# Neighbourhood attention: the scores of a pair of heads computed one pair of units further ahead on TensorE

### Which function is being tuned?

```python
def neighbourhood_attention(q, k, v, k_ctx, v_ctx, rpb):   # per block of 16 query columns, 32 key columns
    s_loc = jnp.einsum('brnqhd,brinjhd->bhrnqij', qg, kg).astype(jnp.float32) * scale + bias[None]
    s_loc = jnp.where(col_ok[:, :, None, :], s_loc, -jnp.inf)
    s_loc = s_loc.reshape(B, H, rows, ncb, NA_QC, kh * NA_KC)
    s_ctx = jnp.einsum('brnqhd,bmhd->bhrnqm', qg, k_ctx).astype(jnp.float32) * scale
    p = jax.nn.softmax(jnp.concatenate([s_loc, s_ctx], axis=-1), axis=-1).astype(v.dtype)
    ...
    o = jnp.einsum('bhrnqij,brinjhd->brnqhd', p_loc, vg) + jnp.einsum('bhrnqm,bmhd->brnqhd', p_ctx, v_ctx)
```

### What was edited?

Only the order of PE's instructions in neighbourhood attention changes. Before, the scores of units u and u + 1 were issued at step u of the units, for even u, after a wait for the exponential of unit u - 3. Now step 0 issues the scores of units 0 to 3, and each later even step u those of units u + 2 and u + 3, after a wait for the exponential of unit u - 1. The scores still come first in their step, ahead of the multiplication with V and of the turning. Step 1's projection, in the first layer, now stands behind four units' scores where it stood behind two.

```diff
                             score(u, 0)
                             score(u, 1)
-                        elif u < U and u % 2 == 0:
-                            if u >= 4:
-                                pe.wait_ge(a_p, ub + (u - 2))
-                            for part in range(2):
-                                for x in range(2):
-                                    score(u + x, part)
+                        elif kind == NA and u % 2 == 0:
+                            for first in (0, 2) if u == 0 else (u + 2,):
+                                if first >= U:
+                                    continue
+                                if first >= 4:
+                                    pe.wait_ge(a_p, ub + (first - 2))
+                                for part in range(2):
+                                    for x in range(2):
+                                        score(first + x, part)
                         if u == 1 and kind == NA and ZN[l] == 4:
```

### What does the profiler show before the change?

How to read it: one execution, slowest core, us unless ns; L and a number is a source line. 1 busy time by engine, 2 the same in 40 slices (tenths; PEclk the granted TensorE clock), 3 DMA queues, 4 the chain that set the end, 5 groups by cost and what they waited for, 6 DMA issues and landing times.

```text
span 5059.1 us, 40815 instructions
## 1 busy us (share of the span) xinstructions
PE 4318.7 (85%) x12169; PEld 2041.5 (40%) x12169; DVE 3303.8 (65%) x8021; ACT 1230.8 (24%) x3178; POOL 1482.3 (29%) x1365
## 2 busy tenths in 40 slices
PE   7979999979888888877799998878978888788876
PEld 3545555434333333333344443545433333333322
DVE  3256464357777777777877774255267777777776
ACT  1245000012222222222222221244112222222221
POOL 0000011014444444444444441000024444444443
PEclk8997999989999999999999999988989999999999
DMA  5110344249999999999999996100359999999998
GB/s 194 52 43 7 113 156 168 95 165 420 417 420 420 406 417 416 412 420 413 406 418 421 421 420 256 59 34 31 130 232 421 420 417 417 415 416 416 410 420 353
DMA packets 231679, 1529.20 MB, mean 302 GB/s; under 512 B 26922, under 2 KB 27690, under 8 KB 63042
## 3 DMA queue, kind: packets, MB, share of 16 engines
q0 software_dynamic: 195872, 1384.26, 66.6%
q1 hardware_dynamic: 35444, 142.68, 7.6%
q10 hardware_dynamic: 176, 0.08, 0.0%
HBM read 1515.30 MB, written 11.62 MB: 302 GB/s over the span
## 4 chain that ended last, share of the span: by engine, by line
PE 45%; DMA 28%; DVE 19%; ACT 4%; issue 3%; POOL 0%; SPq 0%; DVEq 0%; ACTq 0%; POOLq 0%
DMA arena<-in_peer_uv,expert_u 27%; PE PS L838 16%; DVE arena L1426 8%; PE PS L777 5%; PE PS L623 4%; PE PS L640 3%; PE PS L796 3%; PE PS L782 2%; PE PS L810 2%; PE PS L761 2%; PE PS L711 2%; PE PS L701 2%; PE PS L665 1%; PE PS L745 1%; ACT arena L1085 1%
## 5 line engine op out<-in xcount | busy, mean ns | idle before, releaser
L838 PE MATMUL PS<-arena 128*128 128x512 f32 x5120 | 2407.7, 616 | 534.3 <-ACT arena L1085 533.1
L1515 POOL DMA_INDIRECT arena<-in_peer_uv,expert_u x1280 | 1439.1, 1124 | 2660.9 <-PE PS L838 1787.4
L1426 DVE CUSTOM_DVE_ANT_0 arena<-arena,H 128x1024 f32<-128x1024 f32 x1280 | 1544.1, 1224 | 461.7 <-DMA arena<-in_peer_uv,expert_u 443.1
L838 PEld LDWEIGHTS PS<-arena 128*128 128x128 f32 x5120 | 958.3, 195 | 1892.0 <-issue 1126.4
L1080 ACT ACTIVATE arena<-arena 128x2 f32<-128x2 f32 x640 | 130.3, 204 | 2117.3 <-DVE arena L1426 2117.1
L1085 ACT ACTIVATE arena<-ident,arena 128x128 f32<-128x128 f32 x1280 | 444.0, 394 | 146.3 <-DVE arena L1429 145.6
L810 PE MATMUL PS<-arena 128*128 128x512 f32 (+1 forms) x768 | 311.7, 524 | 1.4 <-ACT arena L908 1.4
L1506 POOL DMA_DIRECT2D modb<-in_ada_t x76 | 40.1, 528 | 813.9 <-DVEq L81 813.9
L1429 DVE TENSOR_TENSOR arena<-arena 128x2 f32<-128x2 f32 x640 | 103.4, 162 | 243.7 <-ACT arena L1080 243.7
L810 PEld LDWEIGHTS PS<-arena 128*128 128x128 f32 x768 | 146.8, 192 | 178.0 <-issue 175.0
L623 PE MATMUL PS<-arena 128*128 128x512 f32 (+1 forms) x544 | 197.2, 523 | 12.4 <-DMA arena<-in_w_tok 10.8
(11 more groups left out here) (165 smaller groups left out, 3878.7 us busy)
## 6 DMA issues: line engine op xcount, KB each, us to landing
modb<-in_ada_t POOLq DMA_DIRECT2D x80, 512.0 KB, 4.0
arena<-in_peer_uv,expert_u POOLq DMA_INDIRECT x1280, 13.0
arena<-in_wqs SPq DMA_DIRECT2D x32, 576.0 KB, 8.1
arena<-in_wgb SPq DMA_DIRECT2D x24, 512.0 KB, 10.6
H<-in_wgb SPq DMA_DIRECT2D x4, 2304.0 KB, 9.4
arena<-in_wgb SPq DMA_DIRECT2D x4, 2304.0 KB, 9.1
arena<-in_w_tok SPq DMA_DIRECT2D x4, 2048.0 KB, 13.5
arena<-in_wqk SPq DMA_DIRECT2D x8, 1024.0 KB, 4.9
```

What stands on the lines that cost most here:

```text
L838: mm = pe.matmul(PS[:, 2 * e + half, :], diag[:, c % DIAGS, :], UV[:, c % RING, D + half * 512:D + (half + 1) * 512], start=x == 0, stop=x ...
L1426: dve.tensor_tensor_reduce(row, row, H[:, k, :], 1.0, 0.0, ALU.mult, ALU.add, act_in[:, e, s:s + 1]).then_inc(u_dot, 1)
L1515: pool.indirect_dma_start(UV[:, c % RING, :], None, t["peer_uv"][l], bass.IndirectOffsetOnAxis(ap=expert_u[:, n % AHEAD, s:s + 1], axis=0) ...
```

### What were the times without the change?

| what | value |
|---|---|
| time, median of 3 runs | 5056.53 us (5053.57 to 5061.38) |
| the profiled execution: its time, its span | 5060.95 us, 5059.1 us |
| PE busy | 4318.7 us (85%) |
| DVE busy | 3303.8 us (65%) |
| ACT busy | 1230.8 us (24%) |
| POOL busy | 1482.3 us (29%) |
| chain that ended last, by engine | PE 45%, DMA 28%, DVE 19%, ACT 4%, issue 3% |
| mean granted TensorE clock | 0.956 |
| idle time of DVE before L1235 (64 times), ended mostly by PE L658 | 176.3 us |

### What happened to the run time?

Change in run time: +0.93%.

The changed kernel takes 5097.08 us (median of 4 runs, 5090.86 to 5112.99) against 5055.05 us for the kernel before (4 runs): a ratio of 1.0093, 95% interval 1.0076 to 1.0110. It is 42 us slower. I had forecast 5070 us, slower by 14, with a range that ended at 5083: the direction was right and the size three times too small.

A forecast was written before the change was run, and what follows sets the result against it. DVE set the pace at 4.63 us for two latent units; the change's 5.7 us ring would exceed it. About 10.5 us in layer 0 plus 3.5 in layer 1 gave 14 us more: 5070 us, range 5057 to 5083.

The forecast's parts named there:

- The order of the wait: At even step u, PE's in-order queue stops for exponential u - 1 before multiplying with V and turning unit u, forming a ring.
- The length of the ring: PE and ACT in latent units: scores, V, turning, copies, exponentials and handoffs take 5.7 us for two units against DVE's 4.63.
- The cost per pass at full clock: Neighbourhood attention: 3.3 us later per layer 0 pass, 2.4 where PE's waits go away; 0.9 us per layer 1 pass.
- The sum of 14 us: Whole kernel: about 10.5 us from layer 0's four passes and 3.5 from layer 1, all reaching the end as stages are serial.
- a late start of 1.2 us: Layer 0 passes: the start comes about 1.2 us late behind projection and scores, added to two rings.
- the slack of 1.5 us: Layer 0 passes: DVE's slack of 1.5 us is subtracted from the cost of the rings and late start.
- the gain of 0.4 us: Layer 0 passes: DVE's 0.40 us wait for scores before unit 2 goes away, subtracted from the cost per pass.
- The clock: A larger idle share of PE could lower its granted clock and lengthen the rings; this only widened the range upward.
- mostly within the slack: Layer 1 has one ring, mostly hidden by slack: 0.9 us a pass, 3.5 us in all.
- The removed waits: DVE's 0.4 us wait goes in each layer 0 pass, and about 1 us of similar waits where PE runs slower.
- The way to the other side: PE never stops for exponentials; only removed waits of 0.4 to 1 us in eight passes show: about 5051 us; no separate chance.

### Why was the prediction right on the ring and wrong in its size?

**The cause.** A unit is 128 queries of one head, and a pass of the loop takes the units of two heads. At even step u the change placed PE's wait for the exponential of unit u - 1, and the scores of two later units behind it, ahead of the multiplication with V and the turning (transposition) of earlier units. ACT copies a turned unit before it takes the next exponential, so PE and ACT wait for each other in a closed ring of 5.1 to 5.5 us for two units, longer than the 4.63 us that VectorE needs for them and that had set the pace. With the same scores behind the same wait but issued last in the step, the kernel took 5053.5 us, against 5053.4 us before the change. The stops that the ring puts into PE then brought TensorE's granted clock in this stage from 0.97 and 0.89 (layers 0 and 1) to 0.86 and 0.76, and at 1.2 GHz the ring takes 7.4 to 8.3 us. Of the 48.3 us by which neighbourhood attention grew between the profiled executions, 12.0 were left when the stops were filled with matmuls whose result nobody reads, which kept the clock at 1.00 and 0.98. The other 36.3 us are the clock; the medians agree, 5097 us without the fillers and 5061 with them.

**The order of the wait: right.** The prediction said that PE's queue would stop for the exponential before V and turning, and that DVE would lose the pace. The trace of the changed kernel shows V at 216.29 us, 1.9 us after its operands were copied (214.38), behind 1.06 us of scores. The Trainium skill, "PSUM — Partial Sum Buffer", section "Engine vs sequencer instructions", says that matmuls start and complete in program order, and the trace agrees: V's operands were ready, and it started behind the scores that stand ahead of it. The prediction named the turned unit wrongly: step u turns unit u - 2, not u, and it is unit u - 2 that ACT copies before exponential u. The terms of the ring are the same.

**The length of the ring: right at full clock.** The prediction added up 5.7 us from scores to next scores, for two units of 512 scores a query; the trace has 5.50. The second ring, in which the scores belong to context units and are shorter, took 5.08.

**The cost per pass at full clock: the figure nearly right, in part by luck.** Predicted were 2.4 to 3.3 us a pass in layer 0 and 0.9 in layer 1. Between two passes of layer 0 that both ran at 1.00 it was 2.7 us (48.09 against 45.41). With the clock held up by fillers the passes took 48.2 us against 46.0 on average in layer 0, 2.2 us more, and 41.6 against 40.6 in two passes of layer 1, 1.0 us more, where the kernel before ran at 0.92. The sum of 14 us compares with 12.0 us of stage. But the working does not give its figure: two rings of 1.07 us over VectorE's pace and a late start of 1.2 us make 3.3 us before the slack of 1.5 us and the gain of 0.4 us are taken off, and 1.4 us after, which would have made the sum about 9 us. The rows show no such slack: the first V of the pass came 1.44 us late and the next two steps were 0.46 and 0.78 us longer, and all of it reached the end of the pass. The two rings thus cost 1.24 us and not 2.14, the late start 1.44, and the 1.5 us that were to be hidden were not.

**The clock: this step failed.** The prediction said that a larger idle share of PE could lower the clock and make the rings longer, and put this into the range alone, with 13 us upward and none in the likeliest value. It was the largest term, 36 us. The trace of the kernel before had the warning, a turning of 1.1 us, where 0.66 is usual, in each pass of layer 1, right after PE had waited for DVE:

```profile
3289.77 1.11 PE L711 MATMUL PS<-ident,arena 128*128 128x128 f32 x4 [3.75 <-DVE arena L1284]
```

Every term of the ring but ACT's copies and exponentials is PE time that nearly doubles at half clock: 5.26 us of PE in a slow ring against 2.94 in a fast one, 2.3 us more for every ring that runs slow. In layer 1, which the prediction called "mostly within the slack", there is no slack left at half clock: its first pass grew by 0.6 us only, but the other three by 6.3, 7.1 and 6.9 us.

The Trainium skill, "TensorE: Matmul & The Clock Gate", Part 1, says that "the default state is throttled, and activity releases the throttle", between 1.2 and 2.4 GHz. The runs agree: filled, the ring stands at 1.00 with 4.24 us of PE work in 5.07 us, and in the changed kernel, where PE works 2.94 in 5.08 us, the clock fell to 0.50 in three of the four passes of layer 0.

**The removed waits: right, and too small to matter.** The prediction gave VectorE back 0.4 us ahead of unit 2 in each pass of layer 0. With only units 0 to 3 scored together the kernel took 5055.8 us against 5053.4, no difference beyond the noise, though neighbourhood attention in layer 0 was 2.6 us shorter.

**The way to the other side** (the exponentials come early enough, about 5051 us) did not happen: PE stopped 1.4 to 1.5 us for each exponential. With the scores last in the step the kernel took 5053.5 us.

### What carries over to other kernels?

On an in-order engine, ask of each moved wait what stands behind it and whether the thing waited for depends, through another engine's order, on just that work. If so, add up the whole ring and compare it with the pace that each stretch of the loop has now, its start and its last units too, and not only with that of the engine that is slowest in the middle: with the wait alone, and no scores behind it, the ring (4.48 us) was shorter than VectorE's 4.63, and neighbourhood attention in layer 0 still took 6.6 us more in a profiled execution. Here, putting the early work behind the urgent work in the same step kept the lookahead without the ring. Where PE has to stop again and again, price every PE term of the ring at 1.2 GHz too, in the sum and not in the tail of the range: here the slow clock was three quarters of the loss.

### What did the runs show of the hardware that was not expected?

The clock fell in layer 0 without any long stop. From 264 to 274 us, in the second pass of the changed kernel, PE never stood still for more than 1.5 us and worked 2.9 to 3.4 us of each ring of 5.1 to 5.5, and then fell to half clock; the first pass, with the same rings (5.50 and 5.08 us), kept its full clock to the end. Both profiled executions of the changed kernel show the same lengths of these passes (48.1, 53.1 and 54.4 us), the first at 1.00 and the next two at 0.87 and 0.84. Why the first pass was spared stays open.

Once down, the clock came back late, though PE was then busy for more of each ring (5.26 us of 7.40, against 2.94 of 5.08). In the second pass it stayed down for the remaining units and returned in the projections at the end, of which the first set took 8.2 us and the next 6.87. In the last pass it stayed down from 370.9 to 391 us, and then a turning took 0.63 us again.

120 idle matmuls, of a result that nobody reads, brought the changed kernel from 5097 to 5061 us, and made the kernel before 16 us slower (5069.2 against 5053.4).
